# Conditioning chunks computed by column quarters and transposed on VectorE, and context work spread over two engines

## The diff under test

For all chunks but the gates, the four column groups of the array no longer hold four different row blocks of one chunk: for each of the 16 row blocks k, group g computes the four 32-column strips b*128 + 32*g of the chunk, and all 16 k add up in the bank. A chunk is 64 matmuls of 128 columns in place of 16 of 512. The bank then is 128 x 128, VectorE transposes its 32 x 32 blocks into `MT`, and the bias is added from there; the copy of 512 columns and the fp32 matmuls with `SEL4` are gone. The `warm` matmuls behind the pieces go from 7 to 5. In the stage after the start, `hct` runs for k = 0 to 9 on ScalarE ahead of the first `kv_evac` and for k = 10 to 15 on VectorE behind the third, the value copies of `kv_evac` are on VectorE, and `ctx_k`, `q_mm` and `ctx_v` take other banks and `ctx_k` an earlier place.

```diff
+        def ada_cols(lhs, k, w_k, pb):
             def fn(te):
                 ins = None
-                for i in range(4):
-                    ins = te.matmul(pb2.ap[:, 2 * i:2 * i + 2], lhsT=MT.ap[:, i * 128:(i + 1) * 128],
-                                    rhs=SEL4.ap, start=True, stop=True)
+                for g in range(4):
+                    ins = te.matmul(pb.ap[32 * g:32 * g + 32, 0:128].rearrange("p (b j) -> p b j", b=4), lhsT=lhs.ap[:, k, :],
+                                    rhs=w_k.rearrange("p (b g j) -> p b g j", b=4, g=4)[:, :, g, :], start=(k == 0), stop=(k == 15), tile_position=(0, 32 * g))
                 return ins
-            P.add("tensor", fn, [MT, SEL4], [pb2])
+            return fn
+
+        def ada_take(n, pb):
+            chunk, q = n // 4, n % 4
+            vec(lambda e: e.transpose(out=MT.ap[:, 0:128], in_=pb.ap[:, 0:128]), [pb], [MT])
             mc = MODCOL[chunk]
-            def fn2(e):
-                return e.tensor_tensor(
-                    out=mc.ap[:, q * 4:q * 4 + 4, :],
-                    in0=pb2.ap[:, 0:8].rearrange("p (a b) -> p a b", a=4),
...
+            mt = MT.ap[:, 0:128].rearrange("p (b m) -> p b m", b=4)
+            vec(lambda e: e.tensor_tensor(out=mc.ap[:, q * 4:q * 4 + 4, :], in0=mt[:, :, 0:32:16],
+                                          in1=BADAT.ap[:, chunk * 16 + q * 4:chunk * 16 + q * 4 + 4].unsqueeze(2).to_broadcast([128, 4, 2]), op=ALU.add),
+                [MT, BADAT], [mc])
...
         def ada_pieces(n, pb):
...
-                    for g in range(4):
-                        ins = te.matmul(pb.ap[32 * g:32 * g + 32, :], lhsT=LB.ap[:, 4 * i + g, :], rhs=wp.ap[:, g, :],
-                                        start=(i == 0), stop=(i == 3), tile_position=(0, 32 * g))
...
+                for kk in range(4):
+                    P.add("tensor", ada_cols(LB, 4 * i + kk, wp.ap[:, kk, :], pb), [LB, wp], [pb])
                 warm(8 if i < 3 else 3)
-            vec(lambda e: e.tensor_copy(out=MT.ap, in_=pb.ap), [pb], [MT])
-            ada_stage2(n, pb)
-            warm(7)
+            ada_take(n, pb)
+            warm(5)
...
         def ada_chunk(n, pb=None):
...
+            if n // 4 not in (2, 5):
+                for k in range(16):
+                    P.add("tensor", ada_cols(lhs, k, W.ap[:, k, :], pb), [lhs, W], [pb])
+                wfree(W)
+                ada_flush()
+                ada_take(n, pb)
+                return
...
-            act(Vb[t].ap, src.ap[:, 256:512], AF.Copy, [src], [Vb[t]])
+            vec(lambda e: e.tensor_copy(out=Vb[t].ap, in_=src.ap[:, 256:512]), [src], [Vb[t]])
...
+        hct(0, 10)
         kv_evac(0)
...
         kv_tr(0)
-        hct(0, 3)
         kv_evac(1)
...
         kv_tr(1)
-        hct(3, 7)
         kv_evac(2)
         kv_tr(2)
-        hct(7, 11)
+        hct(10, 16, "vector")
         kv_evac(3)
+        ctx_k(0, PSB[6])
+        ctx_k(1, PSB[7])
         kv_tr(3)
-        hct(11, 16)
         kv_evac(4)
-        ctx_k(0, PSB[2])
         kv_tr(4)
-        ctx_k(1, PSB[3])
         kv_evac(5)
-        q_mm(Wq0, 0, PSB[6])
+        q_mm(Wq0, 0, PSB[0])
         kv_tr(5)
-        rope(PSB[6], 0, 4, 1, QR[0])
-        ctx_v(0, PSB[4])
-        ctx_v(1, PSB[5])
+        rope(PSB[0], 0, 4, 1, QR[0])
+        ctx_v(0, PSB[2])
+        ctx_v(1, PSB[3])
```

More of the change, by code:

```diff
@@ L421, in ada_stage2 @@
                 return
+            raise AssertionError
+        def ada_cols(lhs, k, w_k, pb):
             def fn(te):
                 ins = None
-                for i in range(4):
-                    ins = te.matmul(pb2.ap[:, 2 * i:2 * i + 2], lhsT=MT.ap[:, i * 128:(i + 1) * 128],
-                                    rhs=SEL4.ap, start=True, stop=True)
-                return ins
-            P.add("tensor", fn, [MT, SEL4], [pb2])
+                for g in range(4):
+                    ins = te.matmul(pb.ap[32 * g:32 * g + 32, 0:128].rearrange("p (b j) -> p b j", b=4), lhsT=lhs.ap[:, k, :],
+                                    rhs=w_k.rearrange("p (b g j) -> p b g j", b=4, g=4)[:, :, g, :], start=(k == 0), stop=(k == 15), tile_position=(0, 32 * g))
+                return ins
+            return fn
+        def ada_take(n, pb):
+            chunk, q = n // 4, n % 4
+            vec(lambda e: e.transpose(out=MT.ap[:, 0:128], in_=pb.ap[:, 0:128]), [pb], [MT])
             mc = MODCOL[chunk]
-            def fn2(e):
-                return e.tensor_tensor(
-                    out=mc.ap[:, q * 4:q * 4 + 4, :],
-                    in0=pb2.ap[:, 0:8].rearrange("p (a b) -> p a b", a=4),
-                    in1=BADAT.ap[:, chunk * 16 + q * 4:chunk * 16 + q * 4 + 4].unsqueeze(2).to_broadcast([128, 4, 2]),
-                    op=ALU.add)
-            vec(fn2, [pb2, BADAT], [mc])
+            mt = MT.ap[:, 0:128].rearrange("p (b m) -> p b m", b=4)
+            vec(lambda e: e.tensor_tensor(out=mc.ap[:, q * 4:q * 4 + 4, :], in0=mt[:, :, 0:32:16],
+                                          in1=BADAT.ap[:, chunk * 16 + q * 4:chunk * 16 + q * 4 + 4].unsqueeze(2).to_broadcast([128, 4, 2]), op=ALU.add),
+                [MT, BADAT], [mc])
         def ada_flush(pb2=None):
@@ L451, in ada_pieces @@
                 dma("gpsimd", wp.ap, w_ada[n][:, i * 2048:(i + 1) * 2048].rearrange("p (k n) -> p k n", k=4), "wp%d" % i, "slot", writes=[wp])
-                def fni(te, i=i, wp=wp):
-                    ins = None
-                    for g in range(4):
-                        ins = te.matmul(pb.ap[32 * g:32 * g + 32, :], lhsT=LB.ap[:, 4 * i + g, :], rhs=wp.ap[:, g, :],
-                                        start=(i == 0), stop=(i == 3), tile_position=(0, 32 * g))
-                    return ins
-                P.add("tensor", fni, [LB, wp], [pb])
+                for kk in range(4):
+                    P.add("tensor", ada_cols(LB, 4 * i + kk, wp.ap[:, kk, :], pb), [LB, wp], [pb])
                 warm(8 if i < 3 else 3)
-            vec(lambda e: e.tensor_copy(out=MT.ap, in_=pb.ap), [pb], [MT])
-            ada_stage2(n, pb)
-            warm(7)
+            ada_take(n, pb)
+            warm(5)
         def ada_chunk(n, pb=None):
@@ L569, in build_program, with hct @@
         cload(LN1BT, ln1_bT, grp="b")
-        def hct(k0, k1):
+        def hct(k0, k1, eng="scalar"):
             for k in range(k0, k1):
-                act(HCT[k].ap, CT[k].ap, AF.Identity, [CT[k], MODCOL[0], MODCOL[1]], [HCT[k]],
-                    bias=MODCOL[0].ap[:, k, 1:2], scale=MODCOL[1].ap[:, k, 1:2])
+                if eng == "scalar":
+                    act(HCT[k].ap, CT[k].ap, AF.Identity, [CT[k], MODCOL[0], MODCOL[1]], [HCT[k]],
+                        bias=MODCOL[0].ap[:, k, 1:2], scale=MODCOL[1].ap[:, k, 1:2])
+                else:
+                    vec(lambda e, k=k: e.tensor_scalar(out=HCT[k].ap, in0=CT[k].ap, scalar1=MODCOL[1].ap[:, k, 1:2], scalar2=MODCOL[0].ap[:, k, 1:2], op0=ALU.mult, op1=ALU.add),
+                        [CT[k], MODCOL[0], MODCOL[1]], [HCT[k]])
         kv_bank = {t: PSB[t] for t in range(NKP)}
```

## The computation

```python
def adaln(cond, w_ada, b_ada):
    m = jax.nn.silu(cond) @ w_ada + b_ada          # w_ada: 2048 x 12288
    return m.reshape(cond.shape[0], N_MOD, D_MODEL)
...
mod = adaln(c, w_ada[l], b_ada[l])[:, :, None, :]
mod_c = adaln(c_ctx[None, :], w_ada[l], b_ada[l])[:, :, None, :]
h_ctx = modulate(ctx, mod_c[:, 0], mod_c[:, 1])    # ctx * (1 + scale) + shift
k_ctx, v_ctx = context_kv(h_ctx, w_in[l])
h = modulate(x, mod[:, 0], mod[:, 1])
mix = latent_mixer(h, k_ctx, v_ctx, rope, ...)     # h @ w_in, windowed attention, gMLP, @ w_out
x = layer_norm(ALPHA * x + mod[:, 2] * mix, ...)
ff = squared_relu_mlp(modulate(x, mod[:, 3], mod[:, 4]), w_ff1[l], w_ff2[l])
x = layer_norm(ALPHA * x + mod[:, 5] * ff, ...)
```

## The kernel as it stood

| | us |
|---|---|
| median of 3 runs | 1510.98 |
| the three runs | 1507.45, 1510.98, 1628.3 |
| time of the profiled execution | 1512.51 |
| its span on the slowest core | 1511.0 |
| PE busy in it | 1374.5 (91%) |
| DVE busy | 659.1 (44%) |
| ACT busy | 346.0 (23%) |

### Its profile

How to read it: one execution, slowest core, us unless ns; L and a number is a source line. 1 busy time by engine, 2 the same in 40 slices (tenths; PEclk the granted TensorE clock), 3 DMA queues, 4 the chain that set the end, 5 groups by cost and what they waited for, 6 DMA issues and landing times.

```text
span 1511.0 us, 19878 instructions; the slowest of 8 cores (1502.1 to 1511.0 us)
## 1 busy us (share of the span) xinstructions
PE 1374.5 (91%) x7464; PEld 661.1 (44%) x7464; DVE 659.1 (44%) x1139; ACT 346.0 (23%) x603; POOL 54.3 (4%) x101
## 2 busy tenths in 40 slices
PE   0456799999999999999999999999999999999995
PEld 0122355566544444444444444444444444444442
DVE  0012356677767666752344222333222443222677
ACT  0100346655563006421000111000111000111232
POOL 2002000000000000000000000000000000000000
PEclk9955799999999999999999999999999999999998
DMA  9999997568749994399532523524424335239312
GB/s 176 197 200 196 208 167 133 106 126 148 147 120 178 250 171 90 79 152 177 97 77 56 108 61 63 105 56 84 84 57 98 70 59 108 57 70 157 108 78 90
DMA packets 23182, 179.93 MB, mean 119 GB/s; under 512 B 3312, under 2 KB 7664, under 8 KB 12592
## 3 DMA queue, kind: packets, MB, share of 16 engines
q0 software_dynamic: 15824, 155.42, 54.9%
q1 hardware_dynamic: 7264, 23.23, 4.5%
HBM read 311.26 MB, written 8.39 MB: 212 GB/s over the span
## 4 chain that ended last, share of the span: by engine, by line
PE 82%; DMA 6%; DVE 5%; issue 3%; ACT 3%; another core or an unknown queue 1%; DVEq 0%; POOL 0%; ACTq 0%; POOLq 0%
PE psd L348 33%; PE ps L348 33%; PE ps L510 7%; DMA regW<-w_ada 6%; PE ps L356 2%; ACT regD L337 2%; PE ps L474 1%; PE psd L510 1%; PE ps L719 1%; PE ps L425 1%; DVE regB L871 1%; DVE regA L1079 1%; PE psd L663 1%; DVE regD L1050 1%
## 5 line engine op out<-in xcount | busy, mean ns | idle before, releaser
L348 PE MATMUL psd<-regC,regW 128*128 128x512 bf16 (+1 forms) x1104 | 244.9, 379 | 3.1 <-ACT regC L337 3.1
L348 PE MATMUL ps<-regC,regW 128*128 128x512 bf16 x1040 | 230.0, 379 | 2.2 <-ACT regB L337 1.6
L337 ACT ACTIVATE regD<-ps 128x512 f32<-128x512 f32 (+1 forms) x97 | 60.8, 627 | 537.2 <-PE ps L348 510.1
L348 PEld LDWEIGHTS psd<-regC,regW 128*128 128x128 bf16 x1104 | 109.2, 99 | 132.8 <-issue 5.9
L348 PEld LDWEIGHTS ps<-regC,regW 128*128 128x128 bf16 x1040 | 101.4, 98 | 125.9 <-issue 4.6
L348 PE MATMUL ps<-regW,regB 128*128 128x512 bf16 x512 | 120.9, 379 | 2.7 <-ACT regD L337 2.7
L1038 DVE TENSOR_TENSOR regW<-regD 128x512 bf16<-128x512 f32 x64 | 44.3, 693 | 180.1 <-ACT regD L337 180.1
L348 PE MATMUL ps<-regW 128*128 128x512 bf16 x512 | 120.9, 379 | 0.0
L348 PE MATMUL psd<-regW 128*128 128x512 bf16 x448 | 105.8, 379 | 0.0
L348 PE MATMUL psd<-regW,regB 128*128 128x512 bf16 x448 | 105.8, 379 | 0.0
L510 PE MATMUL ps<-regW,regA 128*128 128x512 bf16 x400 | 97.6, 387 | 8.4 <-DVE regD L552 5.9
(11 more groups left out here) (167 smaller groups left out, 1470.3 us busy)
## 6 DMA issues: line engine op xcount, KB each, us to landing
regW<-w_ff POOLq DMA_DIRECT2D x31, 2048.0 KB, 13.6
regW<-w_ada POOLq DMA_DIRECT2D x23, 2048.0 KB, 22.4
regW<-w_in POOLq DMA_DIRECT2D x7, 2048.0 KB, 18.5
regA<-x_tm SPq DMA_DIRECT2D x8, 1024.0 KB, 24.7
regW<-w_out POOLq DMA_DIRECT2D x4, 2048.0 KB, 18.6
regC<-xT POOLq DMA_DIRECT2D x12, 640.0 KB, 35.1
y<-regA SPq DMA_DIRECT2D x7, 1024.0 KB, 3.9
regB<-xT POOLq DMA_DIRECT2D x4, 640.0 KB, 43.8
```

Source lines behind the costliest of these rows:

```text
L337: return e.activation(out=out_ap, in_=in_ap, func=func, **kw)
L348: ins = te.matmul(ps_ap, lhsT=l, rhs=r, start=(i == 0), stop=(i == n - 1))
```

## Timing with the edit

Faster: a run takes 0.55% less time than it did.

The changed kernel takes 1499.91 us (median of 9 runs) against 1509.46 us for the kernel before (9 runs beside it): ratio 0.9945, 95% interval 0.9934 to 0.9957. Of 1510 us that is 8.3 us less (6.5 to 10.0). In some executions the cores of one die run at a lower granted clock and the time is some per cent longer (1576.0 us for one of the nine), and the ratios compare only the executions without that, so they differ a little from the quotient of the medians.

The account below looks back on a forecast made before the run. It took weight transfers to bound the start until 124 us, TensorE's order from there, and ScalarE's modulations to delay the context keys. Terms 6 + 6 + 0 = 12 us off some 1510 us gave 1498 us, range 1489 to 1510.

Parts of the forecast that it names:

- The later chunks: Eight chunks behind the start, at full clock: issue stretches 64 short matmuls to 1.9 us a chunk, so 0 us gained.
- The way to 1525 us: Rival, start and later chunks: column groups do not overlap with such short matmuls, time 1525 us; no chance of its own.
- The start: Three chunks behind 124 us, where TensorE's order sets the time: two gain 2.3 us each, the last 1.5; together 6.
- The last term: Last chunk of the start, whose turn runs at full clock: gains about 1.5 us.
- The transpose: End of each chunk in the new form: a 128-column transpose, estimated at 0.25 us.
- The context stage: Between 174 and 187 us: modulations split over ScalarE and VectorE, context keys start some 6 us sooner; 6 us gained.

## Review

### Why the prediction was right in its sum and wrong in its terms

**The main cause.** The kernel became 8.3 us faster mainly because eight conditioning chunks behind the start (12 to 19), between attention and output projection work where TensorE is over 94% busy, no longer turn their result with fp32 matmuls. In the new form alone they gave 5.6 us (ratio 0.9963, 0.9953 to 0.9974); with all of the change but them, 2.9 us were left (0.9981, 0.9972 to 0.9991). The traces show where it comes from: the fp32 matmuls with 2 moving columns (32 in the program, 64 records in the profile) took 7.8 us of TensorE's busy time, or 6.7 us at the 0.84 us a chunk that they took in the chain, and what replaces them is a VectorE transpose of 0.33 us a chunk that TensorE does not wait for, while the chunk's own matmuls take 1.08 us in place of 1.05 us.

**The sum was right.** Forecast were 1498 us and 12 us off, range 1489 to 1510; measured were 1499.91 us and 8.3 us off. That the sum came out near is luck, since the errors of its terms cancelled: each of the three was off by some 3 us or more. The range ran from no change to 21 us off, so any one part of the change by itself would have lain in it too.

**The later chunks (forecast 0 us, measured 5.6 us) were the step that failed most.** The prediction expected 64 short pairs of load and matmul to be stretched by issue to 1.9 us at full clock. They took 1.01 us, 16 ns each, close to the 0.9 us that the columns alone need with four column groups at once. The trace before had half of the answer: 16 matmuls of 512 columns in four groups took 0.98 us, so the groups overlapped, though nothing in it priced 64 loads of 32 columns. The guess of a doubled time erased a saving of 0.84 us a chunk that stood in the same trace. The way to 1525 us, by column groups that do not overlap, fell by the same measurement.

**The start (forecast 6 us, measured 2.0 us, interval -0.2 to 4.2).** The forecast was that from 124 us TensorE's order of work, and not the transfers, sets the time, so that two shorter chunks give 2.3 us each and the last 1.5 us. It rested on the trace before, where the pieces of the last chunk waited for VectorE and not for weights. With the start's chunks alone in the new form, TensorE waited 1.8 to 4.8 us (median 3.8 us) for `w_ada` between 135 and 160 us, where in three kernels with the old start no core waited for it: TensorE had been just slow enough to hide the arrival. From the start of the chunk ahead of the last round to the end of the last piece it took 33.5 us, against 34.3 and 34.4 us in two kernels with the old start, so 0.8 to 0.9 us came of the 4.6 us forecast for the first two chunks. The last term held: the tail behind the last piece was copy, fp32 matmuls and bias (0.70, 1.04 and 0.18 us, 2.4 us with the gaps) and is transpose and bias (0.33 and 0.18 us, 0.9 us with the gaps), which is 1.5 us. Together 2.4 us fit the 2.0 us measured. With the change but for these chunks the kernel was as fast (0.9942) as with all of it (0.9945). The transpose, put at 0.25 us without a row for it, took 0.33 us, which matters little.

**The context stage (forecast 6 us, measured 3.2 us alone, 1.7 to 4.8).** The mechanism was right: modulations spread over two engines and ahead of the copies, context keys sooner. By itself the stage shrank by 6.0 us up to the first scores, as forecast. What was missing is the next transfer. The weights of the first query projection are sent for only when a weight slot comes free, at about 121 us, and land 57.6 us later (slowest core of the changed kernel). With the new stage alone they landed 0.2 to 0.5 us before the projection asked for them on six of eight cores. In the full change, where the start is shorter too, it waited 1.7 to 9.4 us for them on all eight. With the projection computed from weights that were already there, the wait went and the stretch from the last piece to the scores fell from 37.7 to 32.3 us. So this landing limits both the start and the stage, which fits that the start's chunks add nothing to the full change; that was not tried by itself. What the wait costs in the final time is not resolved, nor why the stage alone gave 3.2 us in time for 6.0 us at the scores. The traces show two parts of it: 1.1 us more behind the scores on the median core, and two slow cores, which finished the last piece of the start's weights some 5 us late at a granted clock of 0.80 and 0.73, against 0.93 on the others.

**The parts add up** within their intervals: 2.0 + 3.2 + 5.6 = 10.8 us against 8.3 us (6.5 to 10.0), and without the start's part 8.8 us were measured for 3.2 + 5.6 = 8.8.

### What to carry to other kernels

Price small matmuls on a busy TensorE even when each looks trivial: four fp32 matmuls of 2 columns cost 0.84 us a chunk here, nearly as much as the chunk's whole product, and moving the turn to an engine with slack gave 5.6 us of the 6.5 us that it freed in the chain. Time saved in a stretch fed by a transfer queue is paid only if the weights are there sooner; look at the next landing and not only at who waits now, since a chain that is just slow enough hides it. And do not split a gain of half a per cent by stages from one pair of traces: the unchanged start alone differed by 5 us between executions; put parts back one by one and time them.

### What the runs showed of the hardware that was not expected

- Matmuls of 128 columns in four column groups of 32, each with its own weight load, run at 16 ns each at full clock (64 in 1.01 us), although one lasts 219 ns by the profile; at half clock 64 take 1.92 us, the same as 16 of 512 columns. The Trainium skill's page "TensorE: Matmul & The Clock Gate", in "Why this matters for your kernels", says that outputs in distinct column groups let small matmuls run at the same time. This case's trace agrees, and shows it for matmuls four times shorter than the 512 columns of that page's figure.
- The moving operand was read as four pieces of 32 columns, 128 apart, at no visible cost (1.92 us for both forms at half clock).
- A DMA share of 1.00 did not mean that the rate was at its limit: from 44 to 124 us 202 GB/s were moved before and 218 GB/s after, both at share 1.00, on the slowest core of each trace. Whether the sooner requests or the variation between executions made the difference was not tried.
- The clock granted late in the start differed between executions of the same work. From 135 to 160 us it was 0.68 to 0.80 on five cores of the trace before and 0.92 to 0.93 on the other three; in two other kernels with the same start it was 0.93 on six of eight cores and 0.73 to 0.80 on the rest. The cores at 0.80 or less took 37.0 to 38.4 us from the last chunk before the pieces' round to the end of the last piece, and the others 33.4 to 35.2 us. Core 4 of the changed kernel had 0.93 there against 0.80 in the trace before, but that is the usual value of the old start too, and not shown to come from the change.
